# A hybrid decoder layer on eight cores: token norms from rows, own gates from raw weights, queries after the gates

## The edit

Each core gets a second copy of its tokens, `x_rows`, with one token per partition and its 1024 features along the free axis: seven blocks of earlier tokens, one of own tokens, and 18 rows with the 16 halo tokens, the sample token and a padding row. ScalarE squares each block and adds it up in the same instruction; logarithm and exponential then give the reciprocal roots in `rt`, one column for each block, and TensorE transposes broadcast columns into `rb`. The squares of `xp` and `xo` and their sums fall away. The own tokens' f products use the raw float32 weights and `xog`. The q stripes run after all f stripes, and the PSUM banks change accordingly. At the end of the kernel the squares of the last residual are added on VectorE in `ysum`, two products with `ones` replace eight, and the last part of `y` is stored from ScalarE's queue. The core of the diff:

```diff
-PHASES = (("f01", 2), ("q01", 2), ("f23", 2), ("q23", 2), ("i", 4), ("g", 4), ("u", 4), ("mk", 8), ("out", 8), ("cq", 8),
+PHASES = (("f", 4), ("q", 4), ("i", 4), ("g", 4), ("u", 4), ("mk", 8), ("out", 8), ("cq", 8),
...
+ROWS = ((0, 2), (2, 3), (3, 5), (5, 7))
+REST = HALO + 2
...
-                if k == 5:
-                    sp.dma_start(xo[:, :, :], t["x_own"]).then_inc(xo_in, 16)
+            sp.dma_start(xo[:, :, :], t["x_own"]).then_inc(xo_in, 16)
+            load_upto(F_UNIT[2])
+            for n, (a, b) in enumerate(ROWS):
+                sp.dma_start(xt_at(a, b), t["x_rows"][:, a:b, :]).then_inc(xt_in[n], 16)
+            sp.dma_start(xt[2][:, 0, :], t["x_rows"][:, PB, :]).then_inc(xt_in[len(ROWS)], 16)
+            sp.dma_start(xt[2][0:REST, 1, :], t["x_rows"][0:REST, PB + 1, :]).then_inc(xt_in[len(ROWS) + 1], 16)
...
-                if k > SQUARES:
-                    act.wait_ge(sq_added, k - SQUARES)
-                act.activation((acc[:, 0:PRE] if k == 0 else sqt[k % SQUARES][:, :]), xp[:, k, :], ACT.Square).then_inc(sq_made, 1)
...
-            act.activation(sqo[:, :, :], xo[:, :, :], ACT.Square).then_inc(sqo_made, 1)
-            act.wait_ge(xog_made, 1)
-            act.activation(xohl[:, :, 0, :], xog[:, :, :], ACT.Copy).then_inc(xo_hi_made, 1)
+            hi_upto(F_UNIT[2])
+
+            def row_squares(block, rows, n):
+                act.activation(block, block, ACT.Square, accum_out=ssq[rows, n:n + 1]).then_inc(ssq_made, 1)
+
+            for m, (a, b) in enumerate(ROWS):
+                act.wait_ge(xt_in[m], 16)
+                for n in range(a, b):
+                    row_squares(xt_at(n, n + 1)[:, 0, :], slice(0, P), n)
+            act.wait_ge(xt_in[len(ROWS)], 16)
+            row_squares(xt[2][:, 0, :], slice(0, P), PB)
+            act.wait_ge(xt_in[len(ROWS) + 1], 16)
+            row_squares(xt[2][0:REST, 1, :], slice(0, REST), PB + 1)
+
+            act.wait_ge(ssq_made, PB + 2)
+            act.activation(rt[:, 0:PB + 1], ssq[:, 0:PB + 1], ACT.Ln, scale=1.0 / D, bias=eps[:, 0:1]).then_inc(ms_ln, 1)
+            act.activation(rt[0:REST, PB + 1:PB + 2], ssq[0:REST, PB + 1:PB + 2], ACT.Ln, scale=1.0 / D,
+                           bias=eps[0:REST, 0:1]).then_inc(ms_ln, 1)
+            act.wait_ge(ms_ln, 2)
+            act.activation(rt[:, 0:PB + 1], rt[:, 0:PB + 1], ACT.Exp, scale=-0.5).then_inc(rt_made, 1)
+            act.activation(rt[0:REST, PB + 1:PB + 2], rt[0:REST, PB + 1:PB + 2], ACT.Exp, scale=-0.5).then_inc(rt_made, 1)
             hi_upto(F_UNIT[3])
 
-            for n in range(2):
-                act.wait_ge(ss_done, n + 1)
-                cols = slice(n * HC, (n + 1) * HC)
-                act.activation(rb[:, cols], bank[4 + n][:, 0:HC], ACT.Ln, scale=1.0 / D, bias=eps[:, 0:1]).then_inc(rb_ln, 1)
-            act.wait_ge(rb_ln, 2)
-            act.activation(rb[:, 0:PRE], rb[:, 0:PRE], ACT.Exp, scale=-0.5).then_inc(rb_made, 1)
-            act.wait_ge(ss_done, 3)
-            act.activation(rb[:, PRE:PRE + XC], bank[6][:, SS_AT:SS_AT + XC], ACT.Ln, scale=1.0 / D, bias=eps[:, 0:1]).then_inc(rb_ln, 1)
-            act.wait_ge(rb_ln, 3)
-            act.activation(rb[:, PRE:PRE + XC], rb[:, PRE:PRE + XC], ACT.Exp, scale=-0.5).then_inc(rb_made, 1)
+            act.wait_ge(spread, 1)
+            act.activation(rb[:, 0:4 * P], bank[6][:, 0:4 * P], ACT.Copy).then_inc(rb_made, 1)
+            act.wait_ge(spread, 3)
+            act.activation(rb[:, 4 * P:PRE], bank[6][:, 0:PRE - 4 * P], ACT.Copy).then_inc(rb_made, 1)
+            act.activation(rb[:, PRE + HALO:PRE + HALO + OWN], bank[6][:, PRE - 4 * P:4 * P], ACT.Copy).then_inc(rb_made, 1)
...
-            act.wait_ge(zo_made, 1)
+            act.wait_ge(f_evac, 2)
...
-                if n == 0:
-                    act.wait_ge(rt_made, 1)
                 act.activation(vt[:, n, :], bank[4 + n % 2][:, :], ACT.Copy, scale=rt[:, n:n + 1]).then_inc(v_evac, 1)
 
+            act.wait_ge(xog_made, 1)
+            act.activation(xohl[:, :, 0, :], xog[:, :, :], ACT.Copy).then_inc(xo_hi_made, 1)
             value_rows(0)
...
-                if d >= 2:
-                    act.wait_ge(ss4_done, d - 1)
-                act.activation(ysq[:, d % 2, :], xres[:, d, :], ACT.Square).then_inc(x4_sq, 1)
-            act.wait_ge(ss4_done, KB)
+                if d > 2:
+                    act.wait_ge(x4_sum, d - 2)
+                act.activation((ysum[:, :] if d == 0 else ysq[:, d % 2, :]), xres[:, d, :], ACT.Square).then_inc(x4_sq, 1)
+            act.wait_ge(ss4_done, 1)
             rms(rb4[:, :], bank[DOWN_BANK[0]][:, 0:NC], rb4_made, D)
+            a, b = Y_PARTS[2]
+            act.wait_ge(y_end_made, 1)
+            act.dma_start(t["y"][:, a:b, :], y_out_tile[:, a:b, :]).then_inc(stored, 16)
...
-            def square_added(k):
-
-                if k > 1:
-                    dve.wait_ge(sq_added, k - 1)
-                dve.tensor_tensor(acc[:, 0:PRE], acc[:, 0:PRE], sqt[k % SQUARES][:, :], ALU.add).then_inc(sq_added, 1)
...
-                if k >= 4:
-                    square_added(k - 3)
-                if k == KB - 2:
-                    dve.wait_ge(xo_in, 16)
-                    dve.tensor_tensor(xog[:, :, :], xo[:, :, :], g_mix.unsqueeze(2).to_broadcast([P, KB, XC]), ALU.mult).then_inc(xog_made, 1)
...
-            dve.wait_ge(xo_hi_made, 1)
-            dve.tensor_tensor(xohl[:, :, 1, :], xog[:, :, :], xohl[:, :, 0, :].bitcast(F32), ALU.subtract).then_inc(xo_lo_made, 1)
-            for k in range(KB - 3, KB):
-                square_added(k)
-            dve.wait_ge(sqo_made, 1)
-            dve.tensor_reduce(acc[:, PRE:PRE + XC], sqo[:, :, :].rearrange("p k c -> p c k"), AX_X, ALU.add).then_inc(acco_made, 1)
...
+            dve.wait_ge(own_done, 1)
+            lo_upto(F_UNIT[2])
...
+            def own_gate_inputs():
+
+                dve.wait_ge(used, F_UNIT[1] + 1)
+                dve.tensor_tensor(zo[:, 0:3, :], bank[7][:, 0:3 * NC].rearrange("p (h c) -> p h c", h=3), own_rb.to_broadcast([P, 3, NC]),
+                                  ALU.mult).then_inc(f_evac, 1)
+                dve.tensor_tensor(zo[:, 3, :], bank[6][:, 0:NC], own_rb.squeeze(1), ALU.mult).then_inc(f_evac, 1)
...
-            dve.wait_ge(rb_made, 1)
+            dve.wait_ge(spread, 2)
+            dve.tensor_copy(rb[:, PRE:PRE + HALO], bank[7][:, REST_AT:REST_AT + HALO]).then_inc(own_rb_made, 1)
+            dve.tensor_copy(rb[:, PRE + SAMPLE:PRE + XC], bank[7][:, REST_AT + HALO:REST_AT + REST]).then_inc(own_rb_made, 1)
+            dve.wait_ge(rb_made, 2)
             gate_inputs(0)
             gate_inputs(1)
-            dve.wait_ge(rb_made, 2)
-            own_gate_inputs(0)
-            own_gate_inputs(1)
-            query(0)
-            query(1)
+            dve.wait_ge(rb_made, 3)
+            dve.wait_ge(own_rb_made, 2)
+            dve.wait_ge(own_done, 2)
+            lo_upto(F_UNIT[3])
+            own_gate_inputs()
             decay(0)
             decay(1)
             gate_inputs(2)
-            own_gate_inputs(2)
-            value_unit(0)
+            for n in range(4):
+                value_unit(n)
             decay(2)
-            value_unit(1)
-            value_unit(2)
             gate_inputs(3)
-            value_unit(3)
-            own_gate_inputs(3)
-            dve.wait_ge(f_evac, 2 * H)
-            dve.tensor_tensor(zo[:, :, :], zo[:, :, :], go[:, :, :], ALU.add).then_inc(zo_made, 1)
-            dve.wait_ge(rt_done, 1)
-            dve.tensor_copy(rt[:, :], bank[7][:, 0:PB + 1]).then_inc(rt_made, 1)
-            query(2)
-            query(3)
-            decay(H - 1)
+            for h in range(H):
+                query(h)
+            dve.wait_ge(xo_hi_made, 1)
+            dve.tensor_tensor(xohl[:, :, 1, :], xog[:, :, :], xohl[:, :, 0, :].bitcast(F32), ALU.subtract).then_inc(xo_lo_made, 1)
+            decay(3)
...
+                if 0 < d < KB - 1:
+                    dve.wait_ge(x4_sq, d + 1)
+                    if d > 1:
+                        dve.wait_ge(x4_sum, d - 1)
+                    dve.tensor_tensor(ysum[:, :], ysum[:, :], ysq[:, d % 2, :], ALU.add).then_inc(x4_sum, 1)
...
-            def own_forget(h):
-
-                out = bank[(7, 6)[h % 2]]
-                both = out[:, 0:2 * NF].rearrange("p (a c) -> p a c", a=2)
+                if h >= 2 and k == KB - 1 and m == 2:
+                    last.then_inc(used, 1)
+
+            def own_forget(h, made_):
+
+                out = bank[7][:, h * NC:(h + 1) * NC] if h < 3 else bank[6][:, 0:NC]
+                pe.wait_ge(*use_of(F_UNIT[h]))
                 for k in range(KB):
-                    pe.matmul(both, whi(F_UNIT[h], k), xohl[:, k, :, HALO:XC], start=k == 0, stop=False)
-                    last = pe.matmul(out[:, 0:NF], wlo(F_UNIT[h], k), xohl[:, k, 0, HALO:XC], start=False, stop=k == KB - 1)
-                last.then_inc(used, 1)
```

(189 more changed lines are left out.)

1 line of the change is left out of this document (removed).

## The computation

```python
h = rmsnorm(x, g_mix)                                  # D_MODEL 1024, SEQ 1024, one sample token per core
q, f, i, g, u = split(h @ w_in)                        # 512 columns each
logf = log(lb + (1 - lb) * sigmoid(f)); k = (1 - lb) * sigmoid(-f)
o, S = hgrn2_chunked(silu(q), k, i, logf, s0)          # S_t = diag(f_t) S_(t-1) + k_t outer i_t, 4 heads of 128
...                                                    # gate by g, pooling heads over u, output projection,
...                                                    # cross-attention, SwiGLU: x is the residual stream
y = x * rsqrt(mean(x * x) + EPS) * g_final
```

## The kernel as it stood

| what | value |
|---|---|
| time, median of 3 | 376.25 us |
| profiled execution, its own time | 376.42 us |
| its span (slowest core) | 374.7 us (the eight cores 372.6 to 374.7) |
| TensorE (PE) busy | 363.7 us, 97% |
| VectorE (DVE) busy | 150.4 us, 40% |
| ScalarE (ACT) busy | 102.2 us, 27% |
| DMA moved | 77.94 MB |
| sums of squares on TensorE, L1010 and L1012, busy | 1.7 us and 0.5 us |
| TensorE waiting for `xohl`, L977 | 0.6 us |

### One profiled run, no edit

The page is one execution under the profiler, slowest core; times in us unless marked ns, Lnnn a source line. Parts: engine busy times, 40 slices in busy tenths (PEclk is TensorE's granted clock), DMA queues, the critical chain, the costliest instruction groups (busy, mean ns, idle before and its releaser), DMA issues.

```text
span 374.7 us, 6139 instructions; the slowest of 8 cores (372.6 to 374.7 us)
## 1 busy us (share of the span) xinstructions
PE 363.7 (97%) x2672; PEld 342.0 (91%) x2672; DVE 150.4 (40%) x235; ACT 102.2 (27%) x161; POOL 38.1 (10%) x55
## 2 busy tenths in 40 slices
PE   6999999999999999999999999999999999999993
PEld 5878899888888999999998889999999999999993
DVE  0679989932002569732364662141212212110001
ACT  2794940551012387110043241002101001020001
POOL 0006320330000008100300000120000000000001
PEclk9899999999999999999999999999999999999998
DMA  7999610500003899966999452999999999999601
GB/s 127 278 315 307 220 34 26 171 0 2 0 0 117 259 307 169 204 217 216 299 340 361 139 220 86 317 284 310 321 338 298 284 291 312 286 291 304 213 3 56
DMA packets 23787, 77.94 MB, mean 208 GB/s; under 512 B 4176, under 2 KB 5328, under 8 KB 23120
## 3 DMA queue, kind: packets, MB, share of 16 engines
q1 hardware_dynamic: 23472, 77.28, 67.6%
q10 hardware_dynamic: 288, 0.26, 0.6%
HBM read 74.32 MB, written 3.21 MB: 207 GB/s over the span
## 4 chain that ended last, share of the span: by engine, by line
PE 90%; DMA 3%; DVE 3%; SPq 1%; ACT 1%; issue 0%; DVEq 0%
PE pm L956 38%; PE pm L1284 10%; PE pm L967 5%; PE pm L1056 4%; PE pm L1058 4%; PE pm L1057 4%; DMA xp<-in_x_before 3%; PE pm L1117 2%; PE pm L1197 2%; PE pm L1119 2%; PE pm L1118 2%; PE pm L1198 2%; PE pm L1199 2%; PE pm L1085 2%; PE pm L977 2%; DVE xp_lo L638 1%
## 5 line engine op out<-in xcount | busy, mean ns | idle before, releaser
L956 PE MATMUL pm<-xg,raw 128*128 128x129 f32 x832 | 93.6, 274 | 0.0
L956 PEld LDWEIGHTS pm<-xg,raw 128*128 128x128 f32 x832 | 93.2, 191 | 0.0
L1284 PE MATMUL pm<-s,raw 128*128 128x129 f32 x352 | 40.3, 274 | 0.0
L1284 PEld LDWEIGHTS pm<-s,raw 128*128 128x128 f32 x352 | 39.8, 191 | 0.0
L409 ACT ACTIVATE w_hi<-raw 128x1024 fp32r<-128x1024 f32 (+1 forms) x24 | 23.5, 1016 | 43.3 <-DMA raw<-in_weights 32.4
L923 DVE TENSOR_TENSOR ab<-pm,rb 128x258 f32<-128x258 f32 x22 | 9.3, 426 | 62.1 <-PE pm L956 56.9
L606 DVE TENSOR_TENSOR w_lo<-raw,w_hi 128x1024 fp32r<-128x1024 f32 (+1 forms) x24 | 29.8, 1256 | 8.5 <-ACT w_hi L409 8.2
L585 ACT ACTIVATE ab<-ab 128x129 f32<-128x129 f32 x22 | 6.8, 313 | 63.4 <-DVE ab L923 63.4
L956 PE MATMUL pm<-xog,raw 128*128 128x129 f32 (+1 forms) x192 | 23.7, 279 | 0.0
L956 PEld LDWEIGHTS pm<-xog,raw 128*128 128x128 f32 x192 | 22.8, 191 | 0.0
L1056 PE MATMUL pm<-w_hi,xp_hi 128*128 128x512 f32 x56 | 22.4, 400 | 0.0
(11 more groups left out here) (241 smaller groups left out, 568.2 us busy)
## 6 DMA issues: line engine op xcount, KB each, us to landing
raw<-in_weights SPq DMA_DIRECT2D x124, 512.0 KB, 6.5
xp<-in_x_before SPq DMA_DIRECT2D x7, 448.0 KB, 12.8
mem<-in_mem SPq DMA_DIRECT2D x1, 1024.0 KB, 6.6
kc<-in_cache_k SPq DMA_DIRECT2D x1, 1024.0 KB, 8.2
vc<-in_cache_v SPq DMA_DIRECT2D x1, 1024.0 KB, 9.5
out_mem_k<-kT SPq DMA_DIRECT2D x1, 1024.0 KB, 10.5
out_mem_v<-vnat SPq DMA_DIRECT2D x1, 1024.0 KB, 8.0
xo<-in_x_own SPq DMA_DIRECT2D x1, 584.0 KB, 15.0
```

The source lines that it names most:

```text
L956: last = pe.matmul(out, raw[u % NSLOT][:, k, :], x[:, k, cols], start=k == 0, stop=k == KB - 1)
L1284: last = pe.matmul(bank[DOWN_BANK[d]][:, 0:NC], raw[u % NSLOT][:, k, :], s[:, j, :], start=j == 0, stop=j == FB - 1)
```

## Forecast, written ahead of the run

TensorE, busy 97% of the span, was taken to bound the kernel. 4 us later at the third value product less 1.6 us at the end gave 2.4 us slower, shaded for shorter VectorE work: 378.0 us, range 374.5 to 381.0.

## Timing with the edit

The edit cost 0.8% of the run time.

The changed kernel takes 380.56 us (median of 4 runs, 379.04 to 387.03) against 376.38 us before (median of 4, 376.19 to 377.26). The ratio is 1.008, with a 95% interval of 1.0056 to 1.0105: slower by 0.8%, some 3 us. It leaves out the two slow runs of 381.07 and 387.03 us, in which a die or a core was granted a lower clock than the others. The profiled run took 380.05 us with a span of 378.3 us on its slowest core, core 5.

The account below looks back on a forecast made before the run.

Parts of the forecast that it names:

- Landing of the rows near 41 us, norms near 44: Kernel start: last token rows land near 41 us; two squares, logarithms and exponentials on ScalarE give row norms near 44 us.
- TensorE at the transposes near 41.3 us: TensorE reaches the transposes three eighths into a 9.7 us forget pass, near 41.3 us, and waits some 3 us.
- First gate near 49 us, first eviction near 85.5, the third value product 4 us late: VectorE's first gate moves from 41.2 to about 49 us; first value eviction near 85.5 us delays the third value product 4 us.
- The new order of VectorE and ScalarE: Gate 3 about 30 us after the first, before 25; then about 7 us of ScalarE work before the first value eviction.
- The end, 1.6 us: Kernel end: 1.1 us from gaps between blocks of products and about 0.5 us from the last store, 1.6 us less.
- The five gaps of 0.22 us: Last projection on TensorE: blocks follow at 5.14 us for 4.92 us of work; five such gaps go, 1.1 us.
- The strongest way to the other side: Rows land by 39 us, both waits nearly vanish, removed work counts: 373.5 us; chance of faster by over 0.3% is 0.25.

## Review

### Why the prediction was right, and where its sum was off

The prediction said 378.0 us and slower, because token rows that land late make TensorE wait twice: 4 us lost at the third value product, 1.6 us won back at the end. 380.56 us was measured, and both waits are there. The sum left out what TensorE's clock does behind them, and its 4 us came out near the measured value partly by luck.

- **Main cause.** The row norms are ready too late, TensorE waits for them, and on most cores it runs at half its clock behind the waits. Before, the norms came from squares of data that had to be loaded anyway, and the first gate ran at 38.6 to 41.2 us on the eight cores. Now 4.27 MB of rows are loaded and squared on ScalarE first: the norms are ready at 41 to 42.8 us, TensorE has waited 2.8 to 4.6 us by then, and the first gate runs at 47.5 to 50.0 us. The first value eviction follows that gate after 34.8 us on every core, so TensorE waits a second time, 2.1 to 2.3 us. With one block of rows loaded and squares cut to an eighth, the first wait was gone and the second at most 0.7 us; on three other chips that kernel took 0.7 to 1.3 us less than the kernel before, where on a fourth the full change took 1.8 us more. These runs had a lower clock than the measured outcome. So it is shown that late norms make the two waits; their full price at a clock of 0.98 to 0.99 is not.
- **Landing of the rows near 41 us, norms near 44.** Here two errors partly cancel. On core 5 ScalarE last waited for rows until 37.7 us, over 3 us before the landing that was forecast. But ScalarE's part was taken as two squares behind the last row, and four ran behind that wait, so the norms were ready at 42.8 us there (41 to 42.8 us over the cores). Even with one block loaded the nine squares and the roots took 10 us, and the last exponential started at 36.4 to 38.8 us, on a chip where all rows gave 39.6 to 41.3 us. Loads and squares share the cause.
- **TensorE at the transposes near 41.3 us.** It was there at 38.2 us on core 5, so the wait was 4.6 us and not 3. The rows that the prediction had were of core 0 of the kernel before, where the own tokens' products started at 33.2 us; on its other cores they started at 30.6 to 31.7 us, on core 5 at 30.8 us behind a wait of 1.3 us for the split of the own tokens. After the change they start at 28.7 to 30.4 us, and on core 5, without that wait, at 29.1 us. An earlier TensorE made the wait longer and brought the norms no nearer.
- **First gate near 49 us, first eviction near 85.5, the third value product 4 us late.** The product starts at 83.0 to 85.5 us against 78.9 to 81.3 us before, and between the slowest cores that is 4.2 us. This agreement is in part luck. On core 6, with the full clock behind the first wait, the first gate came at 47.5 us, the eviction at 82.3 and the product at 83.0 us, 2.5 us sooner than on core 5. On core 5, with its norms ready at the same time, the slow clock brought them to 50.0, 84.8 and 85.5 us. Norms forecast too late stood in for a slow clock that was not forecast.
- **The new order of VectorE and ScalarE.** The last gate was forecast 30 us behind the first and the eviction some 7 us behind the last; on core 5 it is 27.9 and 6.9 us. In the kernel before the eviction followed the first gate after 34.7 to 35.0 us, but there it had waited some 0.9 us for TensorE. So the new order made this path less than 1 us longer at the higher clock; the first gate, 7.1 to 11.2 us later core by core, is what moved the eviction.
- **The missing term: the clock.** Nothing in the sum was put down for it. On core 5 the granted clock was 0.50 from 43 to 48 us, behind the 4.6 us wait, and 0.51 from 85.5 to 88.5 us, behind the 2.1 us wait. On core 6, whose norms were ready at the same time, it was 1.00 in both. Core 5 reached its first gate 2.5 us later (49.98 against 47.48). From the third value product to the last projection cores 0, 1, 2, 5 and 7 took 246.9 us and cores 3, 4 and 6 took 245.3 to 245.4 us, a further 1.5 us. Together these 4.0 us are about the whole difference between their spans, 378.3 and 374.4 us. Against the same core before, the change cost 1.0 us on core 6, with the full clock behind both waits, -0.3 and 1.6 us on cores 3 and 4, which paid behind the first alone, 1.9 to 3.7 us on cores 0, 1 and 2, and 5.4 and 4.7 us on cores 5 and 7, which paid both times and longest. So by this profile the slow clock behind the waits is the larger part of what the slowest core lost. That is read from the cores of one execution; no run takes the slow clock away and leaves the waits.
- **The end, 1.6 us.** The five gaps of 0.22 us went: 352 products in 39.32 us, against 40.5 us before. For the last store 0.5 us was forecast. From the last of these products to the end of the span it is 6.4 to 7.2 us over the cores, before 6.6 to 7.9 us; core 5 gained 0.8 us and core 0 lost 0.5 us. The new end alone in the kernel before was 0.8 us faster at the lower clock, with overlapping ranges.
- **The strongest way to the other side**, rows by 39 us and a gain, did not come, though rows stopped holding ScalarE at 37.7 us: four squares and the roots still followed, and TensorE was there from 38.2 us.

What stays open: what the two waits alone would cost the slowest core if the clock did not fall, and why it falls behind the same wait on some cores and not on others. Filling the first wait with products kept the clock up (the two groups of transposes 3.5 us apart on every core) and gained nothing, as the products lasted 0.3 to 3.3 us longer than the wait.

### What to carry to other kernels

A second copy of data to make a reduction cheaper is paid for in the time until it lands and is reduced, and all that needs the result moves with it. Find the last thing that waits for that result, add its distance (here 34.8 us from the first gate to the first value eviction), and compare with where the busy engine will be. Where the busy engine is TensorE, count what follows its waits as well as the waits themselves, and judge by the slowest core.

### What the runs showed of the hardware

The same wait was followed by the lower clock on some cores and not on others: after 2.1 to 2.3 us of waiting for the first value eviction, five cores were granted 0.5 of the clock and took 1.5 us longer to the last projection than the other three. Behind the wait for the row norms seven cores fell to 0.50, one of them after 2.8 us of waiting, and core 6 stayed at 1.00 after 3.1 us. Cores of one chip and one execution thus parted by 4 us with the same program. The four chips of the later runs granted less in the dense stages: on one, core 0 of the changed kernel had a mean of 0.97 up to 180 us, 0.86 from 180 to 270 us and 0.81 from 270 to 360 us, where the first profile has 1.00 from 90 us on. There the same change cost 1.8 us instead of some 3. A square of 128 x 1,024 that also adds up comes as two instructions on ScalarE, 1.04 us and a read of the sum of 0.19 us that overlaps it in part: 1.05 us from one to the next.
